# Band products for the pooling, halves moved, and 150 unread products in the last two norms

**Profile.** How to read it: one execution, slowest core, us unless ns; L and a number is a source line. 1 busy time by engine, 2 the same in 40 slices (tenths; PEclk the granted TensorE clock), 3 DMA queues, 4 the chain that set the end, 5 groups by cost and what they waited for, 6 DMA issues and landing times. The chain is left out here.

```text
span 2156.2 us, 29546 instructions
## 1 busy us (share of the span) xinstructions
PE 1806.2 (84%) x11364; PEld 1484.6 (69%) x11364; DVE 1360.4 (63%) x2191; ACT 774.3 (36%) x1244; POOL 898.1 (42%) x845
## 2 busy tenths in 40 slices
PE   7999987999999999899997986796576677667686
PEld 7999986999999999899997876663232233223232
DVE  5766765787477556667745753685787686434352
ACT  5444343544354345654433553322222222101111
POOL 5526500154035420006450120466566666666662
PEclk9999998999999999999998998897789889887788
DMA  7775633565566554357663543688899999999994
GB/s 227 235 285 194 205 107 117 166 223 196 176 212 217 212 187 129 118 173 225 202 203 102 158 140 98 233 301 337 315 361 368 369 353 383 367 382 359 371 369 185
DMA packets 247975, 515.46 MB, mean 239 GB/s; under 512 B 16017, under 2 KB 157634, under 8 KB 247874
## 3 DMA queue, kind: packets, MB, share of 16 engines
q0 software_dynamic: 83024, 301.01, 37.9%
q1 hardware_dynamic: 164178, 211.92, 29.6%
q10 hardware_dynamic: 672, 1.18, 0.2%
HBM read 508.81 MB, written 5.26 MB: 238 GB/s over the span
## 5 line engine op out<-in xcount | busy, mean ns | idle before, releaser
L626 PE MATMUL PX<-hTh,WH 128*128 128x256 f32 x1616 | 466.4, 289 | 22.7 <-DVE WL L1579 14.8
L1579 DVE TENSOR_TENSOR WL<-WR,WH 128x2048 fp32r<-128x2048 f32 x134 | 319.1, 2382 | 236.0 <-ACT WH L1137 235.9
L627 PE MATMUL PX<-hTl,WH 128*128 128x256 f32 x1616 | 460.5, 285 | 0.0
L628 PE MATMUL PX<-hTh,WL 128*128 128x256 f32 x1616 | 460.3, 285 | 0.0
L1137 ACT ACTIVATE WH<-WR 128x2048 fp32r<-128x2048 f32 x134 | 256.1, 1911 | 341.0 <-PE P L628 211.1
L1080 PE MATMUL P<-early_v,M 128*128 128x512 f32 x544 | 266.4, 648 | 115.3 <-issue 76.4
L626 PEld LDWEIGHTS PX<-hTh,WH 128*128 128x128 f32 x1616 | 313.5, 194 | 29.2 <-DVE WL L1579 20.4
L1080 PE MATMUL P<-late_v,M 128*128 128x512 f32 x480 | 239.6, 659 | 109.5 <-issue 61.5
L627 PEld LDWEIGHTS PX<-hTl,WH 128*128 128x128 f32 x1616 | 313.8, 194 | 0.8 <-issue 0.7
L628 PEld LDWEIGHTS PX<-hTh,WL 128*128 128x128 f32 x1616 | 313.4, 194 | 0.0
L1080 PEld LDWEIGHTS P<-early_v,M 128*128 128x128 f32 x544 | 112.1, 210 | 263.9 <-issue 233.8
(11 more groups left out here) (334 smaller groups left out, 3256.8 us busy)
## 6 DMA issues: line engine op xcount, KB each, us to landing
WR<-in_ffn_w_up SPq DMA_DIRECT2D x88, 1024.0 KB, 7.6
WR<-in_ffn_w_down SPq DMA_DIRECT2D x44, 1024.0 KB, 5.3
adaW<-in_w_ada POOLq DMA_DIRECT2D x48, 512.0 KB, 4.9
WR<-in_diff_w_in SPq DMA_DIRECT2D x14, 1024.0 KB, 6.4
WR<-in_w_in SPq DMA_DIRECT2D x13, 1024.0 KB, 6.9
WR<-in_mem_w_kv SPq DMA_DIRECT2D x8, 1024.0 KB, 7.4
WR<-in_peer_wq SPq DMA_DIRECT2D x8, 1024.0 KB, 8.2
WR<-in_pool_w_in SPq DMA_DIRECT2D x6, 1024.0 KB, 6.9
```

Of the source, the lines that this page charges most:

```text
L626: mm(o, wh, xh, start=first, stop=False, skip_group_check=skip)
L627: mm(o, wh, xl, start=False, stop=False, skip_group_check=skip)
L628: return mm(o, wl, xh, start=False, stop=last, skip_group_check=skip)
L1579: tt(split_view(WL, U % 2, kind), raw(c % 2, kind, h), split_view(WH, U % 2, kind).bitcast(F32), ALU.subtract)\
```

**Starting point.**

| what | value |
| --- | --- |
| median of 3 runs (lowest, highest) | 2150.6 us (2148.86, 2153.64) |
| the profiled execution, own time | 2157.53 us |
| its span in the profile | 2156.2 us |
| mean granted TensorE clock | 0.92 |
| TensorE matmul busy | 1806.2 us, 84% |
| VectorE busy | 1360.4 us, 63% |
| ScalarE busy | 774.3 us, 36% |
| GpSimd busy | 898.1 us, 42% |
| DMA | 515.46 MB, mean 239 GB/s |

**Task.**

```python
def multiscale_pool(u, w_group, scale):        # windows (2, 4, 8, 16), one per group of 256 channels
    cs = jnp.cumsum(u32, axis=1)
    for g, w in enumerate(POOL_WINDOWS):
        c = cs[:, :, g]
        prev = jnp.pad(c[:, :S - w], ((0, 0), (w, 0), (0, 0)))
        count = jnp.minimum(jnp.arange(1, S + 1), w).astype(jnp.float32)
        outs.append((c - prev) / count[None, :, None] - u32[:, :, g])
    mixed = jnp.einsum('bsgc,gcd->bsgd', pooled, w_group).reshape(B, S, D_MODEL)
    return mixed * scale

def pool_layer(h, w_in, w_group, scale, w_out, mem_k, mem_v):
    proj = h @ w_in
    u, xq = proj[..., :D_MODEL], proj[..., D_MODEL:]
    mix = multiscale_pool(u, w_group, scale)
    xo = memory_attention(xq, mem_k, mem_v)
    return jnp.concatenate([mix, xo], axis=-1) @ w_out

def second_block(...):
    ...
    h = modulate(rms_norm(x, norm_attn[l]), sh1, sc1)
    x = x + g1[:, None, :] * hybrid_mixer(h, w_in[l], w_out[l], rel_bias)
    h = modulate(rms_norm(x, norm_ffn[l]), sh2, sc2)
    x = x + g2[:, None, :] * peer_ffn(h, peer_wq[l], peer_subkeys[l], peer_u[l], peer_v[l])
```

**Modification.** The window sums become products on TensorE: the values of `u` are now made with tokens on the partitions (`uV`), and GpSimd prepares one band matrix for each window, with the reciprocal counts in it and the identity subtracted. The pool layer's value half 2 goes ahead of the attention, and its group products go into the attention. The group weights are loaded ahead of the attention part of the output weights. In the second attention the projection halves and the output halves stand at other places between the pairs, and the last output half becomes a function of its own. `keep_busy` issues products whose results nobody reads, 14, 72, 20 and 44 of them.

```diff
-    uT = view(MX, KT, PADW)
-    wa = view(MX + 2176, 2, PADW)
-    wb = view(MX + 2720, 2, PADW)
+    uV = view(MX, 2, D)
+    band = view(MX + 2176, 4, T + 128)
...
-    POOL_SLOTS = {i: 2 + i for i in range(4)}
+    POOL_SLOTS = {i: 3 + i for i in range(3)}
...
+    def around(i):
+        fill = IN2_SLOTS.get(i, [])
+        return (fill[:1], fill[1:]) if i < 4 else ([], fill)
...
         first_halves("pool_in")
...
-        attention(heads_of("mem0"), lambda i: half("pool_in", POOL_SLOTS[i]) if i in POOL_SLOTS else None)
-        p = phases["pool_outx"]
-        pe.wait_ge(S["o_ready"], 4)
-        for v in range(2):
-            rows_half(p["U"] + v, 8 + 2 * v, v == 0, False)
-        p = phases["group"]
-        pe.wait_ge(S["pool_lo"], 4)
-        for g in range(4):
...
+        values_half(p["U"] + 2, p["E"] + 2, "pool_in")
...
+        rstd_columns(0)
...
+        def windows(g):
...
+            for b in range(2):
+                c, o = slice(g * 256 + b * 128, g * 256 + b * 128 + 128), P[2 + g % 2]
+                mm(o[:, b * T:b * T + T], uV[:, 0, c], band[:, g, 0:T], start=True, stop=False, skip_group_check=True)
+                last = mm(o[:, b * T + 128:b * T + T], uV[:, 1, c], band[:, g, T:T + 128], start=False, stop=True, skip_group_check=True)
+            last.then_inc(S["band_done"], 1)
...
+        def dense_pool(i):
+            if i in POOL_SLOTS:
+                values_half(p["U"] + POOL_SLOTS[i], p["E"] + POOL_SLOTS[i], "pool_in")
+            if i < 4:
+                windows(i)
+            if i >= 3:
+                mix(2 * i - 6)
+                mix(2 * i - 5)
+        attention(heads_of("mem0"), dense_pool)
+        p = phases["pool_outx"]
+        pe.wait_ge(S["bank_free"], pg["E"] + 4)
+        for v in range(2):
+            pe.wait_ge(S["o_ready"], 2 * v + 2)
+            rows_half(p["U"] + v, 8 + 2 * v, v == 0, False)
...
         ada("final", 0)
+        def keep_busy(n, bank):
+            for _ in range(n):
+                mm(bank[:, 0:T], actH[:, 4, 0:128], actH[:, 5], start=True, stop=True)
+        keep_busy(14, P[4])
         pe.wait_ge(S["std_ready"], NORMS["final"][0])
...
+        keep_busy(72, P[4])
         p = phases["in2"]
...
         half("in2", 3)
+        half("in2", 4)
         pe.wait_ge(S["ik_ready"], 1)
...
-        half("in2", 4)
...
+        def out2_last():
+            U = phases["out2"]["U"] + 3
+            pe.wait_ge(S["lo_ready"], U + 1)
+            for kk in range(2):
+                k = 6 + kk
+                pe.wait_ge(S["o_ready"], ATT["moba"] + k + 1)
+                for d in range(KT):
...
         for i in range(PAIRS + 1):
+            ahead, behind = around(i)
+            if i == 0:
+                half("in2", ahead[0])
             if i + 1 < PAIRS:
                 pair_scores(i + 1)
-            fill = IN2_SLOTS.get(i, [])
-            for j in fill[:1]:
+            for j in ahead if i else []:
                 half("in2", j)
+            if i >= 1:
+                pair_weighted(i - 1)
             if i in OUT2_SLOTS:
                 if OUT2_SLOTS[i] == 0:
                     pe.wait_ge(S["bank_free"], p["E"] + 14)
                 out2_half(OUT2_SLOTS[i])
-            if i >= 1:
-                pair_weighted(i - 1)
-            for j in fill[1:]:
+            for j in behind:
                 half("in2", j)
             if i < PAIRS:
                 pair_transposes(i)
-        out2_half(3)
+        out2_last()
+        keep_busy(20, P[5])
         norm("wq")
...
             last.then_inc(S["htok_tr"], 1)
+        keep_busy(44, P[3])
         p = phases["wq"]
...
@@ ScalarE, second attention @@
             if i < PAIRS:
                 pair_normalise(i)
+            if i >= 4:
+                pair_result(i - 1)
             if i + 1 < PAIRS:
                 pair_exps(i + 1)
...
-            if i >= 1:
+            if 1 <= i < 4:
                 pair_result(i - 1)
...
@@ VectorE, pool layer @@
-                chain(tt(dst[:, :, 16:], src[:, :, 16:], src[:, :, 16 - w:PADW - w], ALU.add))
...
-            chain(tt(pg, src[:, :, 16:], iv, ALU.mult))
-            tt(pg, pg, uT[:, 2 * g:2 * g + 2, 16:], ALU.subtract).then_inc(S["pooled_ready"], 1)
...
+        def pooled_lo(g):
+            dve.wait_ge(S["pool_hi"], g + 1)
+            tt(hTl[:, 2 * g:2 * g + 2].rearrange("p a b -> p (a b)"), P[2 + g % 2][:],
+               hTh[:, 2 * g:2 * g + 2].rearrange("p a b -> p (a b)").bitcast(F32), ALU.subtract).then_inc(S["pool_lo"], 1)
```

More of the change, by code:

```diff
@@ L142, in program @@
     reltab = view(MX + 7424, 32)
-    PADW = T + 16
-    uT = view(MX, KT, PADW)
-    wa = view(MX + 2176, 2, PADW)
-    wb = view(MX + 2720, 2, PADW)
-    inv = view(MX + 3264, 4, T)
+    uV = view(MX, 2, D)
+    band = view(MX + 2176, 4, T + 128)
+    inv = view(MX + 7456, 4, T)
     xq0 = view(MX + 4288, 4, T)
@@ L206, in program @@
         hn_ready hh_ready hl_ready sil_ready act_hi act_lo x_ready dve_chain pool_chain ada_landed ada_sum
-        ada_done mod_ready gmod_ready lam_landed lam_ready lam_exp neglam_ready inv_ready pad_ready pooled_ready pool_hi pool_lo
+        ada_done mod_ready gmod_ready lam_landed lam_ready lam_exp neglam_ready inv_ready pad_ready band_ready band_done pool_hi pool_lo
         group_done mix_hi mix_lo score_done logits_ready neg_max exp_done rsum_ready prob_ready
@@ L291, in program @@
     cols_phase("pool_in", a["pool_w_in"][0], [1024, 1280, 0, 256, 512, 768])
-    phase("pool_outx", lambda: add_rows(a["pool_w_out"][0], [8, 10]))
     def pool_group():
@@ L299, in program @@
     state["E"] += 4
+    phase("pool_outx", lambda: add_rows(a["pool_w_out"][0], [8, 10]))
     phase("pool_out", lambda: add_rows(a["pool_w_out"][0], [0, 2, 4, 6]))
@@ L339, in bank0 @@
     def bank0(name):
-        return 0 if name in ("in2", "diff_in") else 4
+        return 0 if name in ("in2", "diff_in", "pool_in") else 4
     def banks(name):
@@ L359, in heads_of @@
             return [dict(a=ATT[kind] + h, qk=[(xq[:, h], memK[:, l, h])], v=lambda s, h=h: memV[:, l, s, h * 128:h * 128 + 128],
-                         scale=128.0 ** -0.5, base=4 * l, rows=(0, 128), tile=8 + h, diff=False) for h in range(4)]
+                         scale=128.0 ** -0.5, base=4, rows=(0, 128), tile=8 + h, diff=False) for h in range(4)]
         if kind == "diff":
@@ L531, in _ @@
         pool.wait_ge(S["rel_stored"], 16)
[L532 to L537, removed]
         nc.gpsimd.iota(inv[:], pattern=[[0, 4], [1, T]], base=1, channel_multiplier=0,
                        allow_small_or_imprecise_dtypes=True).then_inc(S["pad_ready"], 1)
+        pool.wait_ge(S["mem_tr"], 4)
+        chain(nc.gpsimd.memset(band[:], 1.0))
+        parts = [slice(0, T), slice(T, T + 128)]
+        for c in parts:
+            n = c.stop - c.start
+            last = nc.gpsimd.affine_select(out=band[:, :, c], in_=band[:, :, c], compare_op=ALU.is_ge, fill=0.0, base=0,
+                                           pattern=[[0, 4], [1, n]], channel_multiplier=-1)
+        chain(last)
+        for g in range(4):
+            for c in parts:
+                n = c.stop - c.start
+                last = nc.gpsimd.affine_select(out=band[:, g, c], in_=band[:, g, c], compare_op=ALU.is_ge, fill=0.0,
+                                               base=(2 << g) - 1, pattern=[[-1, n]], channel_multiplier=1)
+        chain(last)
+        ada_piece(2)
+        pool.wait_ge(S["inv_ready"], 4)
+        nc.gpsimd.tensor_tensor(band[:, :, 0:T], band[:, :, 0:T], inv[:], ALU.mult)
+        chain(nc.gpsimd.tensor_tensor(band[:, :, T:T + 128], band[:, :, T:T + 128], inv[:, :, 128:T], ALU.mult))
+        for c in (slice(0, 128), parts[1]):
+            nc.gpsimd.tensor_tensor(band[:, :, c], band[:, :, c], ident[:].unsqueeze(1).broadcast_to([128, 4, 128]), ALU.subtract)\
+                .then_inc(S["band_ready"], 1)
         ada_piece(3)
@@ L652, in values_half @@
             u, e = U % 2, bank0(name) - 4 + E % 2
+            ah, al = operands(name)
             pe.wait_ge(S["lo_ready"], U + 1)
@@ L658, in values_half @@
                     w = slice(k * 256, k * 256 + 256)
-                    xh, xl = hTh[:, k, t * 128:t * 128 + 128], hTl[:, k, t * 128:t * 128 + 128]
+                    xh, xl = ah[:, k, t * 128:t * 128 + 128], al[:, k, t * 128:t * 128 + 128]
                     mm(o, xh, WH[:, u, w], start=(k == 0), stop=False)
@@ L692, in ada @@
             if i == 8:
-                pe.wait_ge(S["rcol_ready"], 1)
+                pe.wait_ge(S["rcol_ready"], 2)
             if i:
@@ L868, in _, with rstd_columns, mix @@
         first_halves("pool_in")
-        pe.wait_ge(S["bank_free"], phases["pool_in"]["E"] + 2)
-        attention(heads_of("mem0"), lambda i: half("pool_in", POOL_SLOTS[i]) if i in POOL_SLOTS else None)
-        p = phases["pool_outx"]
-        pe.wait_ge(S["o_ready"], 4)
-        for v in range(2):
-            rows_half(p["U"] + v, 8 + 2 * v, v == 0, False)
-        p = phases["group"]
```

(146 more changed lines are left out.)

**Estimate beforehand.** TensorE was taken to set the pace in the changed stretches, so its stops were counted: 10 + 10 + 2 + 4 - 5 = 21 us off 2150.6, about 2130 us, range 2117 to 2143.

**After the run.** Run time went down by 1.3%.

The changed kernel takes 2122.74 us (median of 4 runs, 2118.84 to 2129.27), against 2151.76 us (median of 4) for the kernel before on the same chip: ratio 0.9869, interval 0.9837 to 0.9901, so 28 to 29 us less. The profiled execution took 2126.24 us and has a span of 2125.0 us. First the page of the kernel after: span, then busy time, share of the span and instructions.

A forecast was written before the change was run, and what follows sets the result against it.

The forecast's parts named there:

- the term for the pool layer: Pool layer: value half ahead of the attention and group products inside it fill TensorE's stops, less band products; 10 us off.
- the one for the second attention: Second attention: output half covers the previous pair's result, 10 us off; last output half starts earlier, 2 us off.
- 18.7 us of stops: Pool layer: TensorE stands 8.0 us, 5.8 us for softmaxes and 4.9 us before the first scores; about 15 get filled.
- at most 7 us of band products: Pool layer: eight products of 256 and eight of 128 columns, the work of twelve norm products, add about 7 us at most.
- The stop of 8.0 us: Pool layer: TensorE stands 8.0 us for the last attention result, placed ahead of the output products.
- The leaving of VectorE's window adds: Pool layer: the window adds go from VectorE; the forecast named this and gave it no size.
- The unread products of 14, 72 and 20: The 72 fill a 9.4 us stop and keep the clock up; with the 14 and the 20, 4 us off.
- The last 44: Behind the token transposes, on the chain of waits before the wq products: they add about 5 us.
- The slower side: Clock low through the unread products, some 17 us more, and new orders giving only 5 us: about 2163 us; slower 0.04.

**Why the prediction was right in its total and wrong in its largest term.**

The forecast was 2130 us (2117 to 2143), 21 us off; measured were 2122.74 us, 29 us off. The total is inside the range because the range was 13 us wide to each side, not because the sum was right: the term for the pool layer was less than half of what was measured, and the one for the second attention some 3 us too high. Point by point:

**The main cause.** It is the pool layer. With its part of the change alone the kernel took 2132.69 us against 2156.59 us, ratio 0.9886 (0.9868 to 0.9905), and the layer's stretch of the trace, with the memory's key and value products in it, went from 173.0 to 149.5 us in the whole change. In the window of its attention and group products TensorE waited 23.9 us before and 3.8 us after.

**The pool layer was given 10 us and brought 23.5 us.** This is the step that failed: 18.7 us of stops of which 15 would be filled, against at most 7 us of band products, taken as 10 us. It failed in five ways.
- The stop of 8.0 us was read as a wait ahead of the output products. It lay before the last head's weighted product, inside the attention. With 36 and 30 unread products in two other stops of the kernel before, 62 more put where the forecast saw the long stop made the stretch 1.5 us longer; put before the weighted product they made it 6.4 us shorter.
- Two waits were left out of the 18.7 us: 4.3 us of the group products for a bank, and 0.9 us ahead of the output products. The group products' wait fell to 0.4 us. With the group products put back behind the attention a wait of 4.2 us for a bank stood there again and the stretch was 5.1 us longer.
- The leaving of VectorE's window adds was named and priced at nothing, and no reason was given. In VectorE's queue they stood ahead of the attention results. With the sums left out and the old order kept the stretch fell by 10.7 us: the weighted product's wait fell from 8.0 to 4.4 us, that of the transposes from 5.8 to 1.0. In the new order the same number of idle adds costs only 2.6 us. So they were on the path through the order.
- The clock was counted for the norms, not for the pool layer. Of 100 us in its attention and group products, 28 ran at the low level. Keeping it up alone, with unread products in three stops, gave 6.4 us (one run).
- The sum itself was off. Norm products of 5.39 us for eight give 8.1 us for twelve, not 7, and 15 less 7 is 8, not 10. Measured, the band products took 5.2 us (1.31 us for each window).

The trace closes the sum so: over the stretch TensorE stood still for 7.1 us instead of 28.5, which is 21.4 us. It was busy for 142.4 us instead of 144.5, 2.1 us less, although 5.2 us of band products and 0.2 us of two transposes came in; so the products that both kernels have took some 7.5 us less, which goes with a granted clock of 0.97 instead of 0.91. The single effects of 10.7, 6.4 and 5.1 us overlap with these and with each other, and must not be added up. What the value half ahead of the attention brought by itself was not measured.

**The second attention was given 10 + 2 us and brought 11.4 us.** Without unread products the new order brings 9.3 us there, the rest came with them. The mechanism held: the transposes had waited 15.7 us for the previous result and no longer do. Of this, 6.5 us came back as a wait of the weighted products for ScalarE's copy. The share of the last output half was not measured apart.

**The unread products of 14, 72 and 20 were given 4 us, and brought about that.** The norm ahead of the second attention is 1.7 us shorter with the 14 and 72 than without, and the attention behind it 2.2 us; other profiles with them have it up to 3.8 us shorter. The products behind the 72 started at the full clock, as forecast. The 20 gave nothing: the next norm's stretch without the 44 is 18.2 us with the 20 and 18.2 us without them.

**The last 44 were given 5 us of cost and took 5.93 us.** They stand on the chain of waits right ahead of the first query product. Without them the kernel took 2121.26 us, ratio to the kernel before 0.9832 (0.9811 to 0.9853), against 0.9869 (0.9837 to 0.9901) with them; the intervals overlap, so only the trace separates the two. All 150 together bring nothing that can be measured: without any of them the ratio is 0.9853 (0.9836 to 0.9870).

**The slower side**, the low clock through all the unread products, did not come. The 72 took 8.98 us, 0.12 us each, at a granted clock of 1.00, and norm sums ran up to them without a stop.

**What to carry to other kernels.**

When TensorE waits for a result of another engine, look at what stands ahead of that result in the engine's own queue: here 4.2 us of sums and a waiting weight split stood ahead of an operation of 0.42 us. Fill stops with work that is needed before filling them with work that is not, since both kept the clock up here; 72 unread products in a stop of 9.4 us cost nothing, while 44 with no stop behind them cost 5.9 us. Read from the timeline and the source which instruction a stop lies before: the stop of 8.0 us was misplaced by one step of the attention. And list all waits of a stage before pricing it.

**What the runs showed of the hardware.**

TensorE's granted clock fell while the engine was busy without a gap. In the kernel after, the index weights' products of 4 columns follow products of 256 columns at clock 1.00. From 1145.4 us on, in the 4-column products, TensorE is busy for all of 7.20 us, at a mean clock of 0.72 (busy time of TensorE, weight loads, VectorE, ScalarE, GpSimd, then the clock):

```profile
1142.00:1145.30 3.30, 3.30 (x30) 3.30 (x29) 1.43 (x3) 1.91 (x1) 0.00 (x0) 1.00 0.00 0
1145.40:1152.60 7.20, 7.20 (x51) 7.20 (x49) 1.52 (x1) 0.00 (x0) 0.00 (x0) 0.72 0.01 2
```

So a busy TensorE was no sign here of a clock that stays up. The 72 unread products had ended at 1135.9 us, and the products of 256 columns behind them still ran at 1.00.

Products of 256 columns followed each other every 0.21 us at the low level of 1.2 GHz and every 0.12 us at 2.4 GHz. The Trainium skill's page "TensorE: Matmul & The Clock Gate", section "Back-to-back issue gap", gives, for the gap of a single product without its weight load, the columns over 1.2 GHz for the first and the columns over 2.4 GHz plus 2.5 ns for the second, and says that the second under-counts at few columns. By that an estimate is 0.213 us, with which the trace agrees, and 0.109 us, which is less than the 0.12 us that the trace shows; the measurement decides.
